# Handover from the first FFN to the mixing stage: two split-row buffers, row loads on GpSimd's queue, cache loads issued ahead of the splits

**Profile.** One profiled execution on the slowest core, in us unless ns is written; L12 is line 12 of the kernel. 1 busy time (PEld: TensorE's weight loads), 2 busy tenths in 40 slices (PEclk: granted clock), 3 DMA queues, 4 the chain that ended last, 5 costly groups with the idle time before them and its releaser, 6 DMA issues.

```text
span 1958.9 us, 35558 instructions; the slowest of 8 cores (1936.3 to 1958.9 us)
## 1 busy us (share of the span) xinstructions
PE 1822.9 (93%) x13360; PEld 966.5 (49%) x13360; DVE 760.4 (39%) x1401; ACT 768.5 (39%) x1496; POOL 134.6 (7%) x221
## 2 busy tenths in 40 slices
PE   3798899999998499999999999999899999999997
PEld 1244445554444256556565656565344444544443
DVE  1233123222356155554554555544562123322245
ACT  2454100111255366566556565566572110011132
POOL 2012100110003300000000000000000000000000
PEclk9899899999999799999999999999999999999998
DMA  9601910886225232223231323211622210322112
GB/s 173 187 4 18 160 25 2 139 136 97 65 98 118 56 66 70 58 57 77 48 79 35 80 36 93 52 47 33 206 44 43 33 31 8 65 44 33 17 64 119
DMA packets 42262, 137.91 MB, mean 70 GB/s; under 512 B 5456, under 2 KB 7856, under 8 KB 38992
## 3 DMA queue, kind: packets, MB, share of 16 engines
q0 software_dynamic: 25328, 80.99, 25.5%
q1 hardware_dynamic: 16768, 54.65, 7.9%
HBM read 180.18 MB, written 36.22 MB: 110 GB/s over the span
## 4 chain that ended last, share of the span: by engine, by line
PE 84%; DMA 5%; DVE 4%; ACT 3%; issue 3%; POOL 1%; DVEq 0%; ACTq 0%; SPq 0%; POOLq 0%
PE pb L460 80%; PE pb L458 3%; DMA wsall<-w1i 2%; DVE tw L632 1%; DMA RX<-xs 1%; ACT H L470 1%; DMA fd<-RX 1%; ACT tw L470 1%; DVE RX L683 1%; PE pb L1242 1%; DMA kT<-RX 0%; ACT RG L470 0%; DVE RX L644 0%; ACT L470 0%; DVE RG L669 0%
## 5 line engine op out<-in xcount | busy, mean ns | idle before, releaser
L460 PE MATMUL pb<-H,wsall 128*128 128x512 bf16 (+1 forms) x5760 | 1166.2, 351 | 48.4 <-ACT H L470 24.3
L460 PEld LDWEIGHTS pb<-H,wsall 128*128 128x128 bf16 x5760 | 512.6, 98 | 554.7 <-issue 86.7
L470 ACT ACTIVATE tw<-pb 128x512 bf16<-128x512 f32 (+3 forms) x320 | 169.5, 532 | 677.1 <-PE pb L460 667.7
L470 ACT ACTIVATE RG<-pb 128x512 bf16<-128x512 f32 (+3 forms) x688 | 344.5, 532 | 183.5 <-PE pb L460 157.6
L460 PE MATMUL pb<-RG,wsall 128*128 128x512 bf16 (+1 forms) x2080 | 389.0, 349 | 9.0 <-DVE RX L683 8.7
L669 DVE TENSOR_TENSOR RG<-pb,tw 128x512 bf16<-128x512 f32 (+1 forms) x218 | 132.9, 611 | 503.5 <-PE pb L460 448.3
L460 PEld LDWEIGHTS pb<-RG,wsall 128*128 128x128 bf16 x2080 | 186.9, 98 | 208.7 <-issue 14.3
L460 PE MATMUL pb<-RX 68*128 68x512 bf16 (+3 forms) x640 | 215.3, 349 | 26.9 <-ACT RX L470 26.9
L458 PEld LDWEIGHTS pb<-RX,RG 128*128 128x128 bf16 x2176 | 139.2, 97 | 108.0 <-issue 6.9
L683 DVE SCALAR_TENSOR_TENSOR RX<-pb,DER,RX 128x512 f32<-128x512 f32 (+1 forms) x192 | 112.4, 594 | 187.5 <-PE pb L460 182.1
L458 PE MATMUL pb<-RX,RG 128*128 128x65 bf16 x2176 | 169.7, 193 | 3.1 <-ACT RG L470 2.6
(11 more groups left out here) (97 smaller groups left out, 702.4 us busy)
## 6 DMA issues: line engine op xcount, KB each, us to landing
wsall<-w_in POOLq DMA_DIRECT2D x32, 512.0 KB, 6.5
wsall<-w_ada POOLq DMA_DIRECT2D x28, 512.0 KB, 13.5
wsall<-w1i POOLq DMA_DIRECT2D x22, 512.0 KB, 19.1
wsall<-w2i POOLq DMA_DIRECT2D x22, 512.0 KB, 8.2
RX<-xT SPq DMA_DIRECT2D x4, 2048.0 KB
xs<-RX SPq DMA_DIRECT2D x4, 2048.0 KB
kT<-RX SPq DMA_DIRECT2D x32, 256.0 KB
vo<-RX SPq DMA_DIRECT2D x32, 256.0 KB
```

Source lines behind the costliest of these rows:

```text
L460: ins = e.matmul(o, lhsT=l, rhs=r, start=st, stop=sp)
L470: return P.op("scalar", lambda e: e.activation(out=out, in_=in_, func=func, **kw), reads=reads, writes=writes)
```

**Timings so far.**

| | us |
|---|---|
| time, median of 3 runs (lowest to highest) | 1982.29 (1958.72 to 2092.65) |
| profiled execution, its own time | 1960.46 |
| its span, slowest of 8 cores (all: 1936.3 to 1958.9) | 1958.9 |
| TensorE busy in the span | 1822.9 (93%) |
| VectorE / ScalarE / GpSimd busy | 760.4 / 768.5 / 134.6 |
| chain that ended last: TensorE / DMA | 84% / 5% |

**Reference program.**

```python
h = modulate(rmsnorm(x, g_mix), sh2, sc2)
z = h @ w_in                                    # q, k, v, f, conv and gate columns
logf = log_sigmoid(z[..., OFF_F:OFF_B] + b_f)   # (B,H,T), f32
F = cumsum(concatenate([past_logf, logf], -1))  # (B,H,P+T)
s = einsum('bhqd,bhkd->bhqk', q, k_all) * scale + (F[q] - F[k])
p = softmax(where(k_pos <= q_pos, s, -inf)); o = einsum('bhqk,bhkd->bhqd', p, v_all)
```

**Change tried.**

- The split rows of blocks 1 and 3 go to a second buffer, which lies in the first columns of the merged activations `mv`.
- The row loads of pair 0 are issued from within the last block's sums, on GpSimd's queue; before they were issued by SyncE after the q projections of blocks 0 to 2.
- The cache loads of pair 0, and the memsets they need, stand ahead of the first f block; their two loads of cached sums go through GpSimd's queue too.
- Bookkeeping: output and merged buffers that lie over the split buffers wait for them.

```diff
-        FH = RX[0:16, (2 * CH + 12288) // 4:(2 * CH + 12288) // 4 + 768].bitcast(BF16).rearrange(
-            "p (r t) -> p r t", r=3)
+        FHS = [RX[0:16, (2 * CH + 12288) // 4:(2 * CH + 12288) // 4 + 768].bitcast(BF16).rearrange(
+            "p (r t) -> p r t", r=3), RG[0:16, 0:1536].rearrange("p (r t) -> p r t", r=3)]
...
         def f_block(tb):
...
+            FH, B_fh = FHS[tb % 2], B_fhs[tb % 2]
...
             def sums():
+                if tb == 4:
+                    last_sums()
+                    row_loads(0)
+                    return
+                last_sums()
+
+            def last_sums():
...
         def row_loads(c):
             st = c % 2
-            P.dma("sync", lambda e: e.dma_start(out=q_aug[st][64:65, :, :], in_=fd[0:1, 2 * c:2 * c + 2, :]),
+            q_ = "gpsimd" if c == 0 else "sync"
+            P.dma(q_, lambda e: e.dma_start(out=q_aug[st][64:65, :, :], in_=fd[0:1, 2 * c:2 * c + 2, :]),
...
-            P.dma("sync", lambda e: e.dma_start(out=k_aug[st][65:68, :, :], in_=fd[:, 2 * c:2 * c + 2, :]),
+            P.dma(q_, lambda e: e.dma_start(out=k_aug[st][65:68, :, :], in_=fd[:, 2 * c:2 * c + 2, :]),
...
         def cache_loads(c):
...
-                P.dma("sync", lambda e, s=s: e.dma_start(
+                P.dma("gpsimd" if c == 0 else "sync", lambda e, s=s: e.dma_start(
                     out=kc_aug[65:68, s, :, :], in_=fcd[:, 2 * c:2 * c + 2, s, :]),
...
+        pool_set = lambda fn, writes: P.op("gpsimd", fn, writes=writes)
+        pool_set(lambda e: e.memset(kc_aug[64:68, :, :, :].bitcast(F32), bfpair(-1.0)), [B_kcone, B_kcrow])
+        pool_set(lambda e: e.memset(U[:, 0:2], 0.0), [B_u])
         run_mods(wrap(k_units(0, 0)), 0)
         cnt["stat"] = 0
         n_stats(3)
         modq.extend([lambda k=k: n_mod(3, k, 1, 3) for k in range(8)])
+        alias_seed([B_vst, B_vc, B_vcone], B_sq)
+        pool_set(lambda e: e.memset(vc_ext[:, :, :, :, 64:66].bitcast(F32), bfpair(2.0)), [B_vcone])
+        cache_loads(0)
         run_mods(wrap(v_units(0, 0)), 2)
         f_block(0)
...
         f_block(4)
         for tb in (0, 1, 2):
             run_mods(wrap(q_units(0, tb, True)))
-        row_loads(0)
-        alias_seed([B_vst, B_vc, B_vcone], B_sq)
-        pool_set = lambda fn, writes: P.op("gpsimd", fn, writes=writes)
-        pool_set(lambda e: e.memset(kc_aug[64:68, :, :, :].bitcast(F32), bfpair(-1.0)), [B_kcone, B_kcrow])
-        pool_set(lambda e: e.memset(vc_ext[:, :, :, :, 64:66].bitcast(F32), bfpair(2.0)), [B_vcone])
-        pool_set(lambda e: e.memset(U[:, 0:2], 0.0), [B_u])
-        cache_loads(0)
         run_mods(wrap(k_units(0, 3)) + wrap(v_units(0, 3)) + wrap(k_units(0, 4)) + wrap(v_units(0, 4, last=True)))
```

More of the change, by code:

```diff
@@ L847, in build_program @@
         B_ta = [Buf() for _ in range(5)]
-        B_ft1, B_ft2, B_fr, B_fh = [Buf() for _ in range(4)]
+        B_ft1, B_ft2, B_fr = [Buf() for _ in range(3)]
+        B_fhs = [Buf(), Buf()]
         B_flfs = [Buf(), Buf()]
@@ L864, in seed_set0 @@
             alias_seed(flat(B_k[0]) + [B_krow[0], B_kone[0]] + B_stg, xcol(1))
-            alias_seed([B_ft1, B_ft2, B_flfs[0], B_fr, B_fh] + B_ff + B_ob, xcol(2))
+            alias_seed([B_ft1, B_ft2, B_flfs[0], B_fr, B_fhs[0]] + B_ff + B_ob, xcol(2))
             alias_seed([B_flfs[1]], xcol(0))
         seed_set0()
-        alias_seed(flat(MB) + B_pt + [B_u, B_upad], allg)
+        alias_seed(flat(MB) + B_pt + [B_u, B_upad] + B_fhs[1:], allg)
         alias_seed([B_kc, B_kcrow, B_kcone], [WSB[0], WSB[1]])
@@ L1397, in build_program @@
         alias_seed(flat(B_q[1]) + [B_qrow[1], B_qone[1]] + B_v[1] + [B_vone[1]],
-                   xcol(2) + [B_ft1, B_ft2, B_flfs[0], B_fr, B_fh] + B_ff)
+                   xcol(2) + [B_ft1, B_ft2, B_flfs[0], B_fr, B_fhs[0]] + B_ff)
+        alias_seed(B_ob, B_fhs[0:1] + B_ff + [B_fr])
+        alias_seed(MB[0], B_fhs[1:])
         const_rows(1)
```

**Predicted.** TensorE was taken as the bound only when fed, waiting 34.3 us on ScalarE's evictions; first score 22 to 23 us earlier, about 1 us from the clock, 3 us charged for early loads: 20 off 1960, 1941 us, range 1926 to 1969.

**After the run.** The kernel now needs 0.56% less time.

The changed kernel takes 1950.44 us (median; lowest 1947.73), the kernel before 1958.72 beside it: ratio 0.9944, 95% interval [0.9923, 0.9965], so about 11 us (7 to 15) less by the ratio; the two medians are 8.3 us apart. Some executions of either kernel are slower, at a lower granted clock on one die, and the ratios leave them out. The median before in the table further up came from three executions (1958.72, 1982.29 and 2092.65), those given here from twenty each. The profiled execution took 1947.98 us (before 1960.46).

The account below looks back on a forecast made before the run.

Parts of the forecast that it names:

- The key store behind the row loads on SyncE's queue: SyncE's queue before the first score matmul: freed of row loads and cached sums, the key store goes at about 642, landing by 645.
- The second buffer lets the last split end at about 642 us: GpSimd's splits, which waited 11.1 us for stores from one buffer: the last ends at about 642, then limited by VectorE's sums.
- The row loads, allowed 3 us: Loads of split rows after the last split's 1.7 us store: 3 us allowed, first score matmul at about 649.
- 3 us charged for the early loads: About 1 MB of cache loads moved into a stretch with DMA engines 0.97 busy: 5 us of traffic, charged as 3 us.
- The sum of 20 us: Whole kernel: first score 22 to 23 us earlier, about 1 us from the clock, 3 us charged; 20 off 1960.
- 1 us given back by the clock: Gap before the first score matmul: the granted clock of 0.57 there gives back about 1 us more.
- The way to the other side: Early loads stall TensorE 25 us or more before 645, memsets and loads delay GpSimd: about 1968 us; over 2% slower 0.04.
- these 4 us: SyncE's queue in the kernel before: the two small loads of cached sums, put at 4.24 us, ahead of the key store.

**Why the prediction was right in direction and too high in size.**

The forecast was 20 us less, 1941 us. Measured were 1950.44 us: about 11 us less by the ratio (7 to 15), 8.3 by the medians. That lies inside the range of 1926 to 1969, but this range held no change at all as well. The main cause of the missing gain is a wait on GpSimd's queue that the forecast did not have: the second of two 12 KB loads of cached sums waited 21.4 us for the first. With that wait taken out and nothing else changed the kernel took 1938.4 us.

Distances below run from the norm matmuls of block 3, the same point of the program in every kernel.

- **The key store behind the row loads on SyncE's queue: right.** The forecast said that this store, held behind the loads of F's split rows, was what kept ScalarE and through it TensorE. With the row loads gone from that queue ScalarE's wait for key stores fell from 24.5 to 1.3 us. With them put back into it, the first score matmul stood 71.7 us after the norm matmuls, as in the kernel before (71.2), instead of 61.5.
- **The second buffer lets the last split end at about 642 us, 41.4 after the norm matmuls: not in the changed kernel.** There it ended at 654.2, 55.2 after them, because the first split could not begin before 630.7. With the cache loads put back behind the splits it ended 41.3 us after them, as forecast. With one buffer instead of two the changed kernel took 1958.9 us, so the buffer is worth 8.5 us. The row loads, allowed 3 us, held the first score until 4.1 us after the last store had landed.
- **3 us charged for the early loads: the term that was mis-sized.** I spread 5 us of traffic over stores and did not ask what else waits on GpSimd's queue. The two small loads of cached sums write separate halves of one tile under one token, the mark by which the program orders writes to it, so GpSimd waited for the first to land before it issued the second; and that first one was issued behind about 3 MB of weights and cache in the same queue. GpSimd's first split began 17.0 us later than before. With separate tokens for the two loads and nothing else changed the kernel took 1938.4 us, 0.9898 [0.9882, 0.9914] of the kernel before, and the first score came 7.9 us earlier than in the changed kernel. With the one token kept and all the cache loads put back behind the splits it came 12.7 us earlier: this is what stands against the 3 us.
- **The sum of 20 us.** With separate tokens the gain is 20.3 us by the medians, but the first score stood 53.6 us after the norm matmuls where the forecast, with its charge of 3, has 51 to 52; that is 17.6 us earlier than in the kernel before, so that the total meets the forecast is in part luck.
- **1 us given back by the clock: not shown.** The granted clock from 645 to 672 us rose from 0.57 to 0.81, but from 621 to 645 us it fell from 0.86 to 0.66, where TensorE was busy 13.3 us instead of 18.0. No run sets the clock's share apart.
- **The traffic by itself.** With the wait for the token gone, the first store of split rows still took 14.4 us behind the loads and the third split waited 6.95 us for it. With the cache loads put back behind the splits the first score stood 48.9 us after the norm matmuls (the forecast, without its charge: 48 to 49), but their lateness was then paid: 1941.6 us in all. In that run too the second load of cached sums waited 7.9 us for the first, so how much of the lateness is the traffic's and how much the token's stays open. Between these two places for the loads the intervals do not decide.
- **The way to the other side** that was named, memsets and loads ahead of the splits delaying GpSimd, is what happened in part: the memsets were done by 607 us, in time for the first running sum; the loads were not, and cost the wait above, with 4.6 us of TensorE's work pushed out of the stretch from 621 to 645 us.

The wait stood in the trace of the kernel before as well, where SyncE's queue carried the two loads (who waited for whom: total, times, longest):

```profile
SPq L203 <- DMA wsall<-fcd: 4.0, 1, 4.0
```

The forecast counted these 4 us as the length of the two loads. They are SyncE's wait for the first load before it issues the second, and they came along when the loads moved to GpSimd's queue.

In the changed kernel the issue rows do not show how long such a load takes: the row of the one that held up everything is 0.61 us long. The Trainium skill, Perfetto Trace Analysis, section "DMA Instruction — SWDGE (GPSIMD)", says that the profiler's end of a DMA issued by GpSimd is when its descriptors have been written, not when the data has moved; the trace agrees. From issue to landing the two equal loads took (DMA issues of the changed kernel: tiles, queue, count, size, us to landing):

```profile
wsall<-fcd POOLq DMA_DIRECT2D x1, 12.0 KB, 21.3
...
wsall<-fcd POOLq DMA_DIRECT2D x1, 12.0 KB, 2.1
```

The Trainium skill, DMA: Bandwidth & Descriptors, section "SWDGE vs HWDGE vs iDMA", says that only one queue is allocated for DMAs issued from GpSimd and that a DMA engine drains its ring packet by packet; that fits a small load that takes 21.3 us behind large ones and 2.1 us once they are through. No run put the small loads ahead of the large ones, which would test it.

**What to carry to other kernels.**

Before a DMA goes onto a queue of an engine that also computes, list what that DMA waits for and what stands in front of it: a wait there stops the engine's arithmetic, here 21.4 us. Two writes to separate parts of a tile want a token each. When a load is moved ahead, look for small transfers behind it whose landing gates something: here loading ahead cost 8.8 us (1950.4 against 1941.6 with the loads put back) while such a wait stood; once it was gone (1938.4) the early place was no worse than the late one, where the wait was still in. In a chain of DMAs, ask of each duration whether it is the transfer's or a wait between two issues.

**What the runs showed that was not expected.**

- The parts do not add up: row loads and cached sums on GpSimd's queue alone gave 0.9960 [0.9944, 0.9976] of the kernel before, the whole change 0.9944 [0.9923, 0.9965], and the whole change without its second buffer 1.0004 [0.9994, 1.0014].
- GpSimd, 7% busy over the span, set the pace of VectorE and TensorE here: one running sum on VectorE waited 7.8 us for GpSimd's read of an older one, the key eviction waited behind it, and TensorE stood still for 8.6 us.
- A 48 KB store of split rows landed 14.4 us after its issue behind the large loads on GpSimd's queue, and, in the same run (separate tokens), 2.0 to 2.1 us once they were through.
